# Values while x arrives, own tokens beside pair 0, keys beside the last two groups, memory behind the chain

### What is the reference?

```python
xn = rms_norm(h, norm_mix); proj = xn @ w_in          # h: 512 x 2048
# A: chunked attention, 8 heads of 64, clipped relative bias
# B: RWKV-7 time mixing, 16 heads of 64 (8 pairs), low-rank decay and gate
# C: sliding-window attention, 8 heads, 2 key/value heads, sinks, T5 bias
h = h + concat([y_a, y_b, y_c], -1) @ w_out
xn, mn = rms_norm(h, norm_x), rms_norm(mem, norm_mem)  # mem: 256 x 2048
h = h + softmax((xn @ x_wq) @ (mn @ x_wk).T * 128**-0.5) @ (mn @ x_wv) @ x_wo   # per head, 4 heads
h = h + square(relu(rms_norm(h, norm_mlp) @ mlp_w1)) @ mlp_w2                   # 2048 -> 8192 -> 2048
out = rms_norm(h, norm_final)
```

### Which lines change?

While x arrives, A's values are projected instead of the first half of its keys. Four small own units follow, then pair 0's projection with two of the other sixteen own units after each of its eight units. A's keys become groups 8 and 9 of the pair projection, in stages 8 and 9. C's attention moves into stage 1, A's attention behind the last chain stage, where four units of w_out, the memory's keys and values and the other twelve units of w_out follow. Two stages of 24 positions (0 and 10) are gone. The norm's sums are taken per token (eight matmuls of one column) and spread to a row by one matmul with a scaled identity. The ring's slots join in another order; slots over the activations (ring b) wait for the end of the key projection, as they waited for that of pair 7. Buffers change places accordingly.

```diff
-N_AK1 = 2 * UNITS
-N_AV = N_AK1 + UNITS
-N_PAIR = N_AV + KT
-N_SPLIT = N_PAIR + UNITS * PAIRS
+N_PAIR = 3 * UNITS
+N_AK = N_PAIR + UNITS * PAIRS
+N_SPLIT = N_AK + 2 * UNITS
 T_LAST_ELEM = PAIRS
 T_LAST_CHAIN = PAIRS + 1
-STAGES = PAIRS + 3
+STAGES = PAIRS + 2
...
-WO_ORDER = list(range(12, 16)) + list(range(0, 4)) + list(range(4, 12))
+WO_ORDER = list(range(12, 16)) + list(range(0, 12))
 K_WO = OWN_UNITS
-K_MEMK = K_WO + 8
+K_MEMK = K_WO + 4
 K_MEMV = K_MEMK + 4
-K_WOB = K_MEMV + 4
-K_XQ = K_WOB + 8
+K_WOA = K_MEMV + 4
+K_XQ = K_WOA + 12
...
+K_C = K_WO
+K_B = K_C + 5
+K_C1 = K_B + RING_B
+K_A0 = K_C1 + 1
+K_A1 = K_A0 + 1
+K_C0 = 43
+K_A23 = K_MEMV + 4 + 17
...
+def own_after(u):
+
+    return (4 + 2 * u, 5 + 2 * u)
...
-                elif k == K_WO:
-
-                    sp.wait_ge(s["o_mm"], 2)
-                elif k == K_WO + 1:
-
-                    sp.wait_ge(s["mem_summed"], 1)
-                elif K_B <= k < K_B + RING_B:
-
-                    sp.wait_ge(s["w_used"], N_SPLIT - UNITS + 2 * ((RING_SLOT[k] - RING_A) % 4 + 1))
-                elif k == K_C0:
-
-                    sp.wait_ge(s["za_mm"], PAIRS)
-                elif K_C <= k < K_C + 5:
+                elif K_C <= k < K_B:
 
                     sp.wait_ge(s["xT_ev"], PAIRS)
                     sp.wait_ge(s["y_mm"], PAIRS - 1)
+                elif K_B <= k < K_C1:
+
+                    sp.wait_ge(s["w_used"], N_SPLIT - UNITS + 2 * ((RING_SLOT[k] - RING_A) % 4 + 1))
                 elif k == K_C1:
 
                     sp.wait_ge(s["y_mm"], PAIRS)
+                elif k == K_A0:
+
+                    sp.wait_ge(s["sc_mm"], 1 + A_TILES)
+                elif k == K_A1:
+
+                    sp.wait_ge(s["sc_max"], A_TILES)
+                elif k == K_C0:
+
+                    sp.wait_ge(s["o_mm"], 2)
                 elif k >= K_A23:
 
                     sp.wait_ge(s["unit_used"], K_MEMV + 4)
                 sp.dma_start(ring(k), w_stream[k]).then_inc(landed[RING_SLOT[k]], 16)
 
+            def x_unit(u):
+                sp.dma_start(x_t[:, 2 * u:2 * u + 2, :].rearrange("p k n -> p (k n)"), x_turned[u]).then_inc(xt_in[u], 16)
+
+            x_unit(0)
             for u in range(UNITS):
-                sp.dma_start(x_t[:, 2 * u:2 * u + 2, :].rearrange("p k n -> p (k n)"), x_turned[u]).then_inc(xt_in[u], 16)
-                split_unit(2 * u)
-                split_unit(2 * u + 1)
-            for k in range(RING_A):
+                if u == 0:
+                    for i in range(3):
+                        split_unit(i)
+                    x_unit(1)
+                else:
+                    if u + 1 < UNITS:
+                        x_unit(u + 1)
+                    for i in range(3):
+                        split_unit(3 * u + i)
+                if u >= 4:
+                    stream_unit(u - 4)
+            for n in range(N_PAIR, N_SPLIT - 2):
+                split_unit(n)
+                u = n - N_PAIR - 3
+                if 0 <= u < UNITS:
+                    for k in own_after(u):
+                        stream_unit(k)
+            for k in range(K_C, K_B):
                 stream_unit(k)
-            for n in range(N_AK1, N_SPLIT):
+            for n in range(N_SPLIT - 2, N_SPLIT):
                 split_unit(n)
-                for k in own_after(n - 6):
-                    if n - 6 < N_PAIR and k + RING_A < OWN_UNITS:
-                        stream_unit(k + RING_A)
-                if n == N_PAIR + 20:
-                    stream_unit(K_WO)
-                if n == N_PAIR + 40:
-                    stream_unit(K_WO + 1)
             for k in range(K_B, K_ALL):
...
-            V.tensor_scalar(rms_row[:, :], bank(BANK_ROW), 1.0 / D, RMS_EPS, ALU.mult, ALU.add).then_inc(s["norm_mean"], 1)
+            V.tensor_scalar(rms_tok[:, :], ps[:, BANK_ROW, 0:4], 1.0 / D, RMS_EPS, ALU.mult, ALU.add).then_inc(s["norm_mean"], 1)
             dve.wait_ge(s["norm_root"], 1)
-            V.reciprocal(rms_row[:, :], rms_row[:, :]).then_inc(s["norm_ready"], 1)
+            V.reciprocal(rms_tok[:, :], rms_tok[:, :])
             dve.drain()
             dve.wait_ge(s["xg_ready"], 4)
-            dve.wait_ge(s["w_used"], N_AK1 - 1)
+            V.tensor_tensor(rms_diag, over(ident[:, :], 4), each(rms_tok[:, :], P), ALU.mult).then_inc(s["norm_ready"], 1)
+            V.tensor_scalar(av[:, AV_EVAC[0], :], bank(BANKS_AV[AV_EVAC[0]]), rms_tok[:, AV_EVAC[0]:AV_EVAC[0] + 1], None,
+                            ALU.mult).then_inc(s["av_ev"], 1)
+            dve.wait_ge(s["own_turned"], 1)
+            V.tensor_copy(rms_row[:, :], bank(BANK_ROW)).then_inc(s["row_ev"], 1)
...
+            for n in range(N_PAIR, N_PAIR + SPL - 1):
+                split_lo(n)
+            for b in AV_EVAC[1:]:
+                V.tensor_scalar(av[:, b, :], bank(BANKS_AV[b]), rms_tok[:, b:b + 1], None, ALU.mult).then_inc(s["av_ev"], 1)
             V.tensor_copy(rms_op[:, 0:L], rms_row[:, T0:])
...
-                tile_unit(n + 1, u, BANKS_AK[0])
+                for kt in (2 * u, 2 * u + 1):
+                    n += 1
+                    pe.wait_ge(s["w_split"], n + 1)
+                    for m in range(4):
+                        mp = slice(m * P, (m + 1) * P)
+                        last = split_mm(bank(BANKS_AV[m]), act_hi[:, kt, mp], act_lo[:, kt, mp], w_hi[:, n % SPL, :],
+                                        w_lo[:, n % SPL, :], kt == 0, kt == KT - 1)
+                    last.then_inc(s["w_used"], 1)
 
...
             own_unit(0)
             pe.wait_ge(s["even_sum"], UNITS - 1)
             pe.wait_ge(s["odd_sum"], UNITS - 1)
-            mm(bank(BANK_ROW), ones[:, :], x_even[:, :], start=True, stop=False)
-            mm(bank(BANK_ROW), ones[:, :], x_odd, start=False, stop=True).then_inc(s["norm_mm"], 1)
+            for b in range(4):
+                part_of = slice(b * P, (b + 1) * P)
+                mm(ps[:, BANK_ROW, b:b + 1], x_even[:, part_of], ones[:, 0:1], start=True, stop=False)
+                last = mm(ps[:, BANK_ROW, b:b + 1], x_odd[:, part_of], ones[:, 0:1], start=False, stop=True)
+            last.then_inc(s["norm_mm"], 1)
             own_unit(1)
+            pe.wait_ge(s["norm_ready"], 1)
+            mm(bank(BANK_ROW), ones[:, :], rms_diag.rearrange("p a b -> p (a b)"), start=True, stop=True).then_inc(s["own_turned"], 1)
             own_unit(2)
-
-            def ak1_bank(m):
-                if m == 0:
-                    pe.wait_ge(s["lora_free"], 1)
-                else:
-                    pe.wait_ge(s["in_evac"], 1)
-
-            for n in range(N_AK1, N_AV):
-                tile_unit(n, n - N_AK1, BANKS_AK[1], ak1_bank)
-                own_stage(n - N_AV)
-                for k in own_after(n):
+            own_unit(3)
+            for u in range(UNITS):
+                for kt, m, j in tile_steps(u):
+                    proj_unit_step(0, u, j == 0, j == 3, kt, m)
+                own_stage(u)
+                for k in own_after(u):
+                    if k == 4:
+                        pe.wait_ge(s["av_ev"], 4)
+                    if k == OWN_FIRST:
+                        pe.wait_ge(s["row_ev"], 1)
                     own_unit(k)
...
+            pe.wait_ge(s["g_ready_own"], 1)
+            pe.wait_ge(s["gate_up_in"], 32)
...
+            last.then_inc(s["gate_mm"], 1)
...
+            for t in range(1, STAGES):
                 (q, elem), (c, chain) = elem_pair(t), chain_pair(t)
                 for p in range(POSITIONS):
                     u, third = divmod(p, 3)
                     if chain:
                         chain_stage(third, c, u)
-                    if t == 0:
-                        attention_stage(p)
-                    if t == 1 and 1 <= p <= A_TILES:
-                        attention_out(p - 1)
                     if elem:
                         elem_stage(p, q)
...
+                    if t == 1:
+                        second_attention(p)
+                    if t == T_LAST_CHAIN:
+                        if p == 1:
                             pe.wait_ge(s["mem_summed"], 1)
-                            pe.wait_ge(s["in_evac"], in_evac_of(PAIRS - 1, 1))
+                            pe.wait_ge(s["xT_ev"], PAIRS)
                             for b in range(MEM_BLOCKS):
-                                last = mm(ps[:, 1, b:b + 1], mem_red[:, b * P:(b + 1) * P], ones[:, 0:1], start=True, stop=True)
+                                last = mm(ps[:, BANK_MEM_SUM, b:b + 1], mem_red[:, b * P:(b + 1) * P], ones[:, 0:1],
+                                          start=True, stop=True)
                             last.then_inc(s["norm_mm"], 1)
-                        output_first(p)
...
                         if p == 2:
                             pe.wait_ge(s["rk_ready"], 1)
                             pe.wait_ge(s["x_ev"], X_PER_PAIR * PAIRS)
-                            mm(bank(5), ones2[:, :], r_own[:, :, :].rearrange("p a b -> p (a b)"), start=True,
```

(201 more changed lines are left out.)

439 lines of the change are left out of this document (142 added, 297 removed).

### Where does the old version spend its time?

One profiled execution on the slowest core, in us unless ns is written; L12 is line 12 of the kernel. 1 busy time (PEld: TensorE's weight loads), 2 busy tenths in 40 slices (PEclk: granted clock), 3 DMA queues, 4 the chain that ended last, 5 costly groups with the idle time before them and its releaser, 6 DMA issues.

```text
span 1110.2 us, 23401 instructions; the slowest of 8 cores (1094.7 to 1110.2 us)
## 1 busy us (share of the span) xinstructions
PE 945.3 (85%) x10586; PEld 522.7 (47%) x10586; DVE 365.5 (33%) x725; ACT 205.6 (19%) x460; POOL 68.8 (6%) x117
## 2 busy tenths in 40 slices
PE   8979999979999999999988999989866666666764
PEld 6656566756767777776654444433211111111111
DVE  6566324576564656555434212110000000000001
ACT  6312112413241423324121210110000000000000
POOL 4620000054000000000000000000000000000000
PEclk9989999989999999999989799989999999999999
DMA  7958853242111211111547746899999999999996
GB/s 196 280 166 265 250 159 95 77 114 80 50 50 42 87 41 45 46 45 39 164 171 246 230 150 227 273 340 340 330 337 342 329 335 340 341 324 340 345 329 215
DMA packets 43747, 226.90 MB, mean 204 GB/s; under 512 B 5136, under 2 KB 6160, under 8 KB 20352
## 3 DMA queue, kind: packets, MB, share of 16 engines
q1 hardware_dynamic: 42368, 219.70, 60.7%
q0 software_dynamic: 1136, 5.68, 1.9%
q10 hardware_dynamic: 144, 0.03, 0.0%
HBM read 224.87 MB, written 0.52 MB: 203 GB/s over the span
## 4 chain that ended last, share of the span: by engine, by line
PE 60%; DMA 30%; DVE 5%; issue 2%; DVEq 1%; ACT 1%; SPq 0%; ACTq 0%
DMA ring_c<-in_w_stream 12%; PE ps L1213 10%; DMA ring_b<-in_w_stream 9%; PE ps L1219 9%; PE ps L1214 7%; PE ps L1215 7%; DMA ring_a<-in_w_stream 6%; PE ps L1608 6%; PE ps L1586 5%; PE ps L1750 3%; PE ps L1460 2%; PE ps L1452 2%; DMA w_raw<-in_w_split 2%; PE ps L1288 1%; DMA x_t<-in_x_turned 1%
## 5 line engine op out<-in xcount | busy, mean ns | idle before, releaser
L1213 PE MATMUL ps<-act_hi,w_hi 128*128 128x512 f32 x336 | 154.5, 460 | 12.5 <-DVE lora_pad L853 8.4
L1214 PE MATMUL ps<-act_lo,w_hi 128*128 128x512 f32 x336 | 134.4, 400 | 0.0
L1215 PE MATMUL ps<-act_hi,w_lo 128*128 128x512 f32 x336 | 134.2, 399 | 0.0
L805 DVE TENSOR_TENSOR w_lo<-w_raw,w_hi 128x512 fp32r<-128x512 f32 (+1 forms) x104 | 75.4, 730 | 118.9 <-ACT w_hi L594 118.9
L1198 DVE TENSOR_TENSOR relu_ff<-relu_ff 128x512 f32<-128x512 f32 x8 | 5.5, 692 | 306.1 <-ACT relu_ff L791 306.1
L594 ACT ACTIVATE w_hi<-w_raw 128x512 fp32r<-128x512 f32 (+1 forms) x104 | 63.1, 609 | 152.2 <-PE ps L1215 124.9
L1213 PEld LDWEIGHTS ps<-act_hi,w_hi 128*128 128x128 f32 x336 | 64.1, 191 | 42.5 <-issue 20.4
L1586 PE MATMUL ps<-ring_b,ff_turned 128*64 128x512 f32 x216 | 51.5, 602 | 26.2 <-DMA ring_b<-in_w_stream 25.5
L1215 PEld LDWEIGHTS ps<-act_hi,w_lo 128*128 128x128 f32 x336 | 64.5, 192 | 15.2 <-issue 0.2
L1750 PE MATMUL ps<-ring_b,h_turned 128*64 128x512 f32 x216 | 51.5, 602 | 22.8 <-DMA ring_b<-in_w_stream 22.3
L1214 PEld LDWEIGHTS ps<-act_lo,w_hi 128*128 128x128 f32 x336 | 64.8, 193 | 6.6
(11 more groups left out here) (339 smaller groups left out, 1306.7 us busy)
## 6 DMA issues: line engine op xcount, KB each, us to landing
ring_b<-in_w_stream SPq DMA_DIRECT2D x72, 1024.0 KB, 33.1
ring_c<-in_w_stream SPq DMA_DIRECT2D x56, 1024.0 KB, 33.2
ring_a<-in_w_stream SPq DMA_DIRECT2D x52, 1024.0 KB, 14.1
w_raw<-in_w_split SPq DMA_DIRECT2D x96, 256.0 KB, 3.0
x_t<-in_x_turned SPq DMA_DIRECT2D x8, 512.0 KB, 6.7
ring_a<-in_mem_turned POOLq DMA_DIRECT2D x1, 2048.0 KB, 12.0
w_raw<-in_w_lora SPq DMA_DIRECT2D x8, 128.0 KB, 5.4
ring_a<-in_a_bias POOLq DMA_DIRECT2D x1, 1024.0 KB, 6.0
```

Source lines behind the costliest of these rows:

```text
L805: V.tensor_tensor(w_lo[:, n % SPL, 0:w], w_raw[:, n % RAW, 0:w], w_hi[:, n % SPL, 0:w].bitcast(F32), ALU.subtract).then_inc(s["w_split"], 1)
L1213: mm(dst, a_hi, b_hi, start=start, stop=False)
L1214: mm(dst, a_hi, b_lo, start=False, stop=False)
L1215: return mm(dst, a_lo, b_hi, start=False, stop=stop)
```

### What were the times without the change?

| | |
|---|---|
| time, median of 3 runs | 1111.28 us (1107.28 to 1176.19) |
| profiled execution | time 1111.94 us, span 1110.2 us |
| TensorE (PE) busy | 945.3 us, 85% |
| VectorE (DVE) busy | 365.5 us, 33% |
| ScalarE (ACT) busy | 205.6 us, 19% |
| moved by DMA | 226.90 MB, mean 204 GB/s |
| chain of waits by engine | PE 60%, DMA 30%, DVE 5%, issue 2% |

### What was expected?

The weight stream, started by the last slow ring-slot release, was taken to bound the end: release 30 us earlier, less 12.4 us for four units left to stream, net 18 to 20 off 1111.3, giving 1091 us, range 1074 to 1109.

### Faster or slower?

Change in run time: -1.0%.

The changed kernel takes 1098.79 us (median of 4 runs) where the kernel before takes 1110.84 us (4 runs): ratio 0.9897, 95% interval 0.9872 to 0.9923, some 12 us. One run of each kernel was slow (1176.19 and 1139.02 us): it counts in the median and not in the ratio. The profiled execution took 1100.92 us; its slowest core, core 6, has a span of 1099.2 us, with TensorE busy for 944.1 us (945.3 before) and the same 226.90 MB moved. So work was neither added nor taken to speak of; it was moved.

The account below looks back on a forecast made before the run.

Parts of the forecast that it names:

- What bounds the kernel: From about 700 us on: a stream of weights at 337 GB/s, 3.1 us per unit, TensorE busy 63%.
- The front: Ahead of the pairs: key groups gone, 41 us, group A's softmax, 15 us; first token turn from 219.7 to about 163.
- the case for a slower kernel: Four-slot ring starves pair 0 stage (100 us), attention's chain stands bare behind last stage: 1140 us; over 2% slower 0.05.
- The six stages: From the first pair's token turn to the same place six stages on: stays 299 us, reaching 462 us.
- The last chain stage: Stage with the other keys, from 556 us: 8 x 4 = 32 us, ending at 588 where the old began at 622.
- The work behind it: Behind the last chain stage: 64 memory matmuls 55 us, four output units 7, attention 10, waits 5; ends at 665.
- the 15 us for attention and waits: Behind the last chain stage: attention 10 us and waits 5 us.
- The key projection beside the chain: Last two chain stages with keys beside them: the usual 49.2 us, then 8 x 4 = 32 us for the last.
- The step that failed: End of the memory projections, the last slow release of ring slots: 665 us against 695, 30 us earlier.
- The give-back: Four fewer output units consumed by the memory's end, ring limited by slots: four more units to stream, 12.4 us.

Follow-up runs that it names:

- the experiment: Changed kernel with 21 of 32 products of each key group in stages 8 and 9 left out (126 matmuls): 1085.74 us, ratio 0.9850 to the kernel before.
- experiment 29: Not a run number: the words are "the experiment" followed by the time 29 us; the run is the experiment, 1085.74 us, ratio 0.9850.

### Why was the prediction right, and where it was not?

The prediction was 1091 us in a range of 1074 to 1109, within 2% as the likelier outcome; measured were 1098.8 us, a gain of 12 us where 20 were forecast. The main cause of the outcome: the change brings the end of the memory's value projection forward by 24.1 us (mean of eight cores, 689.2 to 665.1 us), and gives 13.1 us of that back, because four output units (1 MB units of w_out) fewer have been used by then, and the ring of 19 weight slots holds the stream back until they are. The changed kernel, run and profiled again on another chip, has its values' end at 663.6 us and 424.7 us behind it, against 665.1 and 426.5.

- **What bounds the kernel: right.** The MLP's weights stream at 338 GB/s, 3.1 us a unit, after the change as before.
- **The front: right within 2 us.** Taking A's keys (192 matmuls at 0.214 us) and its attention off the time ahead of the pairs was to move the first pair's token turn (the matmuls with which its elementwise work starts) from 219.7 to 163 us. What each of the two was worth was not tested by itself. The 0.214 us is a window's mean over matmuls of all shapes; two of the keys' kind in a row start 0.23 us apart (463.36 and 463.59 in the lines at the end), so that 192 of them are worth 44 us, and the 126 left out in the experiment 29 us and not 27. The turn came at 160.85 (the first line, TensorE's instructions in order of time):

```profile
160.85 1.15 PE L1207 MATMUL ps<-cen,v_s 64*64 64x64 f32 x32
...
169.42 1.97 PE L1364 MATMUL ps<-mem_sums,c_q 64*64 64x128 f32 x16 [3.58 <-DVE c_q L932]
```

  The second line, C's scores, shows what was not counted: C's attention now lies in stage 1 and TensorE waits 3.6 us for its queries. That stage took 56.1 us to the next one's turn, where it took 52.3. The longest of TensorE's waits ahead of stage 2, in the kernel before and then in the changed one (us in all, times, longest):

```profile
PE ps L1213 <- DVE lora_pad L853: 8.4, 1, 8.4
PE ps L1452 <- DVE inv L1045: 7.4, 1, 7.4
```

```profile
PE ps L1260 <- DMA ring_a<-in_w_stream: 5.2, 3, 3.1
PE ps L1364 <- DVE c_q L932: 3.6, 1, 3.6
```

  The 8.4 us for the norm row are gone, and of the 7.4 us for the inversion 0.7 are left; 5.2 us for the ring of four slots are new. The four-slot ring did not starve the pair 0 stage, as the case for a slower kernel had it: 332 GB/s from 100 to 150 us.
- **The six stages: right, partly by luck.** 462 us was forecast for stage 7's turn and 464.0 measured; 511 for the next, 513.5 measured. The six stages took 303.1 us where 299 were forecast, 3.8 of the 4.1 us in the stage that now holds C's attention, and the turn ahead of them came 2.2 us early.
- **The last chain stage: mis-sized.** It was to take 8 steps of 4 us, 32 us. Its eight took 37.3 us, from 557.6 to 594.9; most take 4.41 us, as two successive starts show, and two took 5.6 and 5.2 us:

```profile
567.57 0.33 PE L1207 MATMUL ps<-v_tok,makT 64*64 64x64 f32 x4
...
571.98 0.33 PE L1207 MATMUL ps<-v_tok,makT 64*64 64x64 f32 x4
```

  so that the work behind it began at 594.9 us and not at 588. The work behind it was 72.7 us long and not 77: the memory's 64 matmuls cost 0.86 us each as forecast, and of the 15 us for attention and waits some 11 came. The two errors, 6.9 us late and 4.3 us short, partly cancel in the forecast end of 665 us.
- **The key projection beside the chain: the right sum, half understood.** The forecast took the last two chain stages (8 and 9, which now hold A's keys) as bound by TensorE. At the full clock the last one mostly is: with most of the keys left out a step of its chain took 2.87 to 3.1 us instead of 4.41. But with 27 us of key matmuls left out the stretch from stage 7's turn to the values' end shrank by 4.9 us only (202.6 to 197.7 us, means of eight cores), since the granted clock fell to 0.50 on every core, and a step at that clock took 4.2 us. So in this kernel the keys beside the chain cost little on balance, while taking them and A's attention off the time ahead of the pairs brought the first turn forward by 58.8 us, where 56.7 were forecast. What spoils the gain is what had to make room. From stage 7's turn to the values' end the changed kernel takes 202.6 us, the one before 172.5, since A's attention and the memory's keys now stand bare behind the chain. 54.1 us gained ahead, 30.1 lost there: 24.1 us, within rounding. The 30.1 are net of a gain that the forecast did not name: stage 7 itself took 55.6 us before and takes 49.5 now (means of eight cores).
- **The step that failed: the values' end at 665 us against 695, "30 us earlier".** The 665 came out (667.6 on the slowest core, 665.1 as the mean start of the last memory-value matmul over eight cores). The 695 was core 1's, the slowest core of one execution; the cores' mean is 689.2. The size of the shift was read from one core: 30 us, where the means give 24.1 and the two slowest cores 27.7 (with 16.7 us given back). By the means this is 6 of the 8 us between forecast and result. Most of the rest is in the forecast's own sum: 30 less 12.4 is 17.6 us, and its 1091 us stands for 20.
- **The give-back: right.** 12.4 us were forecast for the four output units that are used later; the stretch behind the values grew by 13.1. In the kernel before, moving four output units behind the memory (and the ring's later slots joining four units sooner) made it 7.9 us slower (ratio 1.0072, 1.0047 to 1.0096), though it took fillers out of a stage. In the changed kernel, with four more output units put ahead of the values, the ratio is 0.9850 (0.9825 to 0.9875) and not 0.9897; with eight more 0.9787 (0.9747 to 0.9826), against 0.9885 for the changed kernel on the same chip, with values 14.4 us later and the stretch behind 23.7 us shorter. With all twelve remaining ones ahead it is 0.9827 (0.9788 to 0.9865): by then another limit by slots binds, ahead of the cross attention's output units, where the queues were 0.24 busy in 10 us. That this second limit accounts for all of the shortfall is read from one trace and was not tested by itself.

### What carries over to other kernels?

Where a stream through a ring ends the kernel, count at the last slow consumer how many units have been used by then, not only when it ends: moving a quick consumer ahead of a slow one can make the slow one end later and the kernel faster. Put work of which none is urgent beside a dependent chain, and see what it pushes out, since that now stands at its full price. Before taking filler away from such a chain, look at the granted clock: here the clock's fall ate most of what the shorter steps gave. Read a shift from the mean of all cores in both kernels, never from the slowest core of one.

### What did the runs show of the hardware?

- Leaving 27 us of matmuls out of two stages with a dependent chain let the granted clock fall to half (0.50 from 570 to 590 us on the slowest core) and saved 4.9 us: a step of the chain took 4.41 us with the filler at 1.00, 2.87 to 3.1 us without it at 1.00, and 4.2 us without it at 0.50. In that execution two cores of one die lay 19 us apart:

```profile
core 0: 1066.1 us, clock 0.964
core 1: 1085.1 us, clock 0.957
```

- Two chips differ: the kernel before took 1101.8 us on one and 1108.4 us on another, and the kernels profiled there had the MLP stream at 340 to 342 and at 336 to 337 GB/s from 750 to 1050 us, so that a time from one cannot be set beside a time from another.
- A recorded matmul of 128x512 lasts 399 to 469 ns on average while the same engine starts one each 0.23 to 0.24 us, so that their records overlap: full busy time is not a full engine. The Trainium skill says as much in "Trainium Kernel Development and Optimization", section Performance Expectations, of matmul busy time; here two in a row, in the changed kernel:

```profile
463.36 0.40 PE L1202 MATMUL ps<-act_lo,w_hi 128*128 128x512 f32 x1
463.59 0.39 PE L1203 MATMUL ps<-act_hi,w_lo 128*128 128x512 f32 x1
```
